# Attention units in a tuned two-model kernel: the values of one unit and the scores of a later one in one piece

**Profiler page.** One profiled execution on the slowest core, in us unless ns is written; L12 is line 12 of the kernel. 1 busy time (PEld: TensorE's weight loads), 2 busy tenths in 40 slices (PEclk: granted clock), 3 DMA queues, 4 the chain that ended last, 5 costly groups with the idle time before them and its releaser, 6 DMA issues.

```text
span 3139.6 us, 36865 instructions
## 1 busy us (share of the span) xinstructions
PE 2954.6 (94%) x15008; PEld 2380.5 (76%) x15008; DVE 1503.1 (48%) x2188; ACT 1019.8 (32%) x1669; POOL 392.0 (12%) x443
## 2 busy tenths in 40 slices
PE   6999999998799999989999799997987999999998
PEld 4778787785688888867887578885765678878886
DVE  6657341425655554265555533337454543443333
ACT  2322222223421221244554422223364442332222
POOL 0210010103600000072330500004000000000000
PEclk8999999999899999999999899998998999999999
DMA  6324221111244433111211243332221223323332
GB/s 243 100 74 147 64 67 44 47 44 37 87 122 127 134 122 108 56 50 55 60 51 47 58 137 129 99 89 69 80 62 61 59 82 96 106 88 94 101 94 74
DMA packets 82264, 271.96 MB, mean 87 GB/s; under 512 B 11439, under 2 KB 14809, under 8 KB 81440
## 3 DMA queue, kind: packets, MB, share of 16 engines
q1 hardware_dynamic: 73008, 245.40, 26.0%
q0 software_dynamic: 7280, 16.68, 1.9%
q10 hardware_dynamic: 1808, 7.53, 0.6%
HBM read 267.36 MB, written 8.95 MB: 88 GB/s over the span
## 4 chain that ended last, share of the span: by engine, by line
PE 81%; DVE 8%; ACT 6%; issue 2%; POOL 2%; DMA 1%; ACTq 0%; DVEq 0%; POOLq 0%
PE bank L613 24%; PE bank L614 23%; PE bank L616 20%; PE bank L618 3%; PE bank L803 3%; PE bank L889 2%; PE bank L879 1%; ACT w_hi L1082 1%; DVE w_lo L1618 1%; DVE h_lat L1762 1%; PE bank L777 1%; PE bank L778 1%; DVE x_lat_lo L1674 1%; DVE small L2019 1%; PE bank L907 1%
## 5 line engine op out<-in xcount | busy, mean ns | idle before, releaser
L613 PE MATMUL bank<-x_lat_hi,w_hi 128*128 128x512 f32 x2032 | 825.8, 406 | 15.5 <-DVE w_lo L1618 15.4
L614 PE MATMUL bank<-x_lat_lo,w_hi 128*128 128x512 f32 x2032 | 797.8, 393 | 0.0
L1618 DVE TENSOR_TENSOR w_lo<-w_raw,w_hi 128x1024 fp32r<-128x1024 f32 (+3 forms) x410 | 483.1, 1179 | 637.7 <-ACT w_hi L1082 636.4
L616 PE MATMUL bank<-x_lat_hi,w_lo 128*128 128x512 f32 x1778 | 697.8, 392 | 0.0
L1082 ACT ACTIVATE w_hi<-w_raw 128x1024 fp32r<-128x1024 f32 (+3 forms) x410 | 400.4, 978 | 450.9 <-PE bank L618 382.0
L613 PEld LDWEIGHTS bank<-x_lat_hi,w_hi 128*128 128x128 f32 x2032 | 384.5, 189 | 125.1 <-issue 34.8
L614 PEld LDWEIGHTS bank<-x_lat_lo,w_hi 128*128 128x128 f32 x2032 | 385.0, 189 | 74.9 <-issue 4.3
L616 PEld LDWEIGHTS bank<-x_lat_hi,w_lo 128*128 128x128 f32 x1778 | 336.5, 189 | 72.8
L613 PE MATMUL bank<-x_ctx_hi,w_hi 128*128 128x256 f32 x864 | 256.5, 297 | 18.6 <-ACT ffn_silu L1106 7.9
L614 PE MATMUL bank<-x_ctx_lo,w_hi 128*128 128x256 f32 x864 | 247.1, 286 | 0.0
L1629 DVE CUSTOM_DVE_ANT_0 dot_out<-w_raw,cond 128x1024 bf16<-128x1024 f32 x176 | 219.8, 1249 | 22.0 <-ACT cond L1570 12.1
(11 more groups left out here) (396 smaller groups left out, 4195.5 us busy)
## 6 DMA issues: line engine op xcount, KB each, us to landing
w_raw<-in_w SPq DMA_DIRECT2D x180, 512.0 KB, 3.6
w_raw<-in_ada SPq DMA_DIRECT2D x88, 512.0 KB, 4.4
w_raw<-in_in SPq DMA_DIRECT2D x62, 512.0 KB, 3.6
w_raw<-in_ret_in SPq DMA_DIRECT2D x48, 512.0 KB, 3.6
w_raw<-in_na_qkv SPq DMA_DIRECT2D x24, 512.0 KB, 3.7
w_raw<-in_w SPq DMA_DIRECT2D x24, 384.0 KB, 3.0
w_raw<-in_ret_out SPq DMA_DIRECT2D x32, 256.0 KB, 2.6
scale_w<-in_ada_scale ACTq DMA_DIRECT2D x4, 1024.0 KB, 14.8
```

The lines of the kernel that those rows point to most:

```text
L613: matmul(o, hi, x[0][:, k, :], start=k == 0, stop=False)
L614: matmul(o, hi, x[1][:, k, :], start=False, stop=False)
L616: matmul(o, lo, x[0][:, k, :], start=False, stop=False)
L1618: tensor_tensor(w_lo[:, slot, 0:n], w_raw[:, i % NRAW, 0:n], w_hi[:, slot, 0:n].bitcast(F32), ALU.subtract).then_inc(s["w_used"], 1)
```

**Starting point.**

| what | before |
|---|---|
| time, median of 3 runs | 3142.36 us (3142.22 to 3143.56) |
| the profiled execution: its time, its span | 3140.89 us, 3139.6 us |
| TensorE busy over the span | 2954.6 us (94%) |
| neighbourhood stretch, 1427 to 1712 us of the span | 285 us, TensorE busy 283.25 us, granted clock 1.00 |
| TensorE waits for weights of softmax (turns, L879): neighbourhood, dilated, block | 1.2 us in 2 waits, 3.3 us in 2, 2.5 us in 2 |
| TensorE waits for copied turns (values, L889) | 8.7 us in 6 waits (dilated and block) |

**Computes.**

```python
# neighbourhood: 16 heads; keys are an 8 x 32 band of latent keys and 256 context keys
s_lat = einsum('bqhd,brnkhd->bhqrk', q * scale, k_band) + bias     # masked to the window
s_ctx = einsum('bqhd,bchd->bhqc', q * scale, k_ctx)
p     = softmax(concat([s_lat, s_ctx], -1), -1)
o     = p_lat @ v_band + p_ctx @ v_ctx                             # then o @ w_out
...
# dilated: per group of heads, softmax((q @ k^T) * scale + bias, masked) @ v, groups joined by their lse
# block ("moba"): softmax((q @ k^T) * scale + bias, causal) @ v
```

**Modification.** The programs of all engines lose the `yield` after a unit's values (for the last unit it stays), so that the values of a unit and what comes next, the scores of the unit after the next or, at the end, the turns of the last unit, are one piece. An attention has 10 pieces where it had 13 (dilated: 14 where it had 17), and the numbers of pieces that each product takes are lowered to match: 4, 5, 4 become 2, 4, 4 in the neighbourhood attention and 5, 5, 3 become 4, 4, 2 in the block attention. The matmuls and vector instructions themselves stay as they are.

```diff
-MOBA_TICKS = {"moba_q": 5, "moba_k": 5, "moba_v": 3}
+MOBA_TICKS = {"moba_q": 4, "moba_k": 4, "moba_v": 2}
+NA_TICKS = {"na_q": 2, "na_k": 4, "na_v": 4}
@@ TensorE, attend
                     values(name, u, v_ready)
-                    yield
+                    if t == len(units):
+                        yield
@@ TensorE, neighbourhood (ScalarE, VectorE and GpSimd likewise)
-                    linear(("na_q", pair), ONLY_LAT, X, x_ready("ln1"), 4)
-                    linear(("na_k", pair), BOTH, X, x_ready("ln1"), 5)
-                    linear(("na_v", pair), BOTH, X, x_ready("ln1"), 4)
+                    linear(("na_q", pair), ONLY_LAT, X, x_ready("ln1"), NA_TICKS["na_q"])
+                    linear(("na_k", pair), BOTH, X, x_ready("ln1"), NA_TICKS["na_k"])
+                    linear(("na_v", pair), BOTH, X, x_ready("ln1"), NA_TICKS["na_v"])
```

More of the change, by code:

```diff
@@ L1431, in neighbourhood @@
                 else:
-                    linear(4)
+                    linear(NA_TICKS["na_q"])
                     evict_q(pair)
-                    linear(5)
+                    linear(NA_TICKS["na_k"])
                     for g in BOTH:
                         evict_k(pair, g)
-                    linear(4)
+                    linear(NA_TICKS["na_v"])
                     for g in BOTH:
@@ L2082, in neighbourhood @@
                 else:
-                    linear(4)
-                    linear(5)
-                    linear(4)
+                    for name in NA_TICKS:
+                        linear(NA_TICKS[name])
                 bg.drain()
```

**Outcome.** About level: a run takes 0.24% more time than it did.

| | before | after |
|---|---|---|
| median of 12 runs each, us | 3142.39 (3140.72 to 3143.57) | 3148.52 (3146.29 to 3155.91) |
| ratio, 95% interval | | 1.0024 [1.0015, 1.0032] |
| profiled execution: time, span, us | 3140.89, 3139.6 | 3151.05, 3149.8 |
| TensorE busy, us | 2954.6 | 2946.7 |

What follows compares the result with a forecast made beforehand. TensorE was taken to bound the kernel where the change acts; 13 to 14 us of waits less 6 us of gain made about 8 us slower, taken as +5 us: 3147 us, range 3137 to 3157.

Steps and rivals of the forecast that it cites:

- The wait in the neighbourhood attention: Last unit's weights take 7.1 us against 6.2 us of TensorE work: about 0.9 us wait in 7 pairs, 6 us.
- the last pair: Last neighbourhood pair, beside the output products: perhaps 1 us more wait.
- The gain of a join: Joining pieces three times in each of 14 attentions, 42 times, saves an estimated 0.15 us each: 6 us.
- The block attention: Wait 3 us above today's 2.5 us: last weights stay behind the next block's split, turns come about 0.7 us earlier.
- Beside the merge: Last block pair, running beside the merge: 2 us of added wait.
- The dilated attention: Dilated attentions: 1.5 us of added wait.
- The rival: Set for the experiments: values-and-scores pieces delay every unit's chain; with last turns apart, 3145 us or more; no chance given.

**Why the prediction was right.**

The prediction was 3147 us, slower, against 3148.5 us measured (6.1 us slower than before, ratio 1.0024 [1.0015, 1.0032]). The main cause of the outcome is the join of the third unit's values with the last unit's turns: TensorE reaches these turns one gap earlier, and the weights of the last unit are not ready. With only this join made, the kernel took 3151.4 us, 10.5 us slower than before; with only this join undone, it took 3130.8 us, 10.1 us faster than before. The cleanest sign is the neighbourhood stage, where the granted clock was alike (TensorE busy at its lower level for 3.4 to 3.7 us in each kernel): 330.0 us before, 332.7 with the change, 336.0 with only this join, 326.1 without it.

Later in the kernel the clock adds to the two differences of about 10 us. In the stages of the dilated and block attentions TensorE was busy at its lower level (1.2 GHz) for 16.1 us before, 16.6 with the change, 23.8 with only the last join and 8.1 with it undone. Half of what these differ by, up to about 4 us of each of the two differences, is an estimate of the clock's part. For the measured 6.1 us the clock is no explanation, since 16.1 and 16.6 us are nearly the same. Why the clock fell in one kernel and not in another is not shown: behind a wait of 2.2 us for the last block weights it fell in the kernel with only the last join, and behind one of 2.3 us at the same place it stayed up in the changed kernel.

- *The wait in the neighbourhood attention.* The prediction put 7.1 us from the end of the last unit's scores to its weights against 6.2 us of other work on TensorE, and so 0.9 us of wait in each of seven pairs. The trace shows 0.80 us in each, and the chain again 7.1 us. For the last pair it put perhaps 1 us more; its waits grew from 1.2 to 2.1 us. The whole attention waits 7.7 us for weights, where it waited 1.2 us.
- *The gain of a join.* It was put at 0.15 us for each of the 42. In the neighbourhood attention the mean came out: the three joins of a pair together give 0.46 us against 0.80 us of wait, which makes a pair 0.34 us longer (36.86 to 37.20 us). But the joins are not alike: with only the two joins of values and scores a pair lasts 0.51 us less (0.25 us each), while the join of values and turns gives 0.06 us, or 0.13 us by the starts of the matmuls. The trace shows why a join of values and scores gains. In the kernel before the scores start 0.1 us later than a product's matmul would, and behind the values the second matmul starts 0.23 instead of 0.12 us after the first; the join takes away one such pair of gaps, and the scores then follow the values with no gap of their own. The turns had no gap ahead of them to lose. The Trainium skill, TensorEngine Tiling (Array Packing), section "Key Properties", says that a change of tiling mode drains TensorE. The gains fit this in kind: products and turns use 128*128, values 128*64, scores 64*128; joining values and scores removes one change of shape (0.25 us), joining values and turns none (0.06 to 0.13 us). That the change of shape is the cause is not shown: behind the turns, where no shape changes, the second matmul also starts 0.20 instead of 0.12 us after the first.
- *The block attention.* Predicted: 3 us of wait more, since its last weights stay behind the next weight block's split while its turns come earlier. In the three pairs beside block products this came out: the low part of the next block, 1.23 us on VectorE, stands ahead of the last weights, and the last turns wait 2.3 us instead of 1.2 in two of the pairs and 0.8 us in the third, where they did not wait before, 2.9 us more in all. The prediction did not have another wait: the turns of the second unit, too, wait 0.7 us in each pair, 2.1 us. With the gains of the joins these pairs take 4.0 us more.
- *Beside the merge.* Predicted 2 us, measured 4.2 us: waits of 1.7 and 1.5 us for weights and 1.2 us for the bank of the values. With only the last join undone 2.9 us remain, so only a part of this belongs to the last join.
- *The dilated attention.* This term had the wrong sign: predicted 1.5 us more, measured 1.4 us less in its stage. The changed kernel does make a new wait there (2.5 us for the last weights of the first pair). But TensorE's longest wait for the second dilated pair's first values tile falls from 8.8 to 4.1 us. ScalarE copies this tile out behind the last piece of the recurrence (10.6 us after the last matmul of the tile's product in the kernel before, 5.9 us after it with the change), and fewer attention pieces bring that piece forward. The wait goes with the number of pieces of a dilated attention: 8.8 us with 17, 4.8 with 16, 3.9 with 15, 4.1 with 14. That it shortens because the recurrence's pieces run earlier is read from the traces and not tried by itself.

So the direction and the main wait were foreseen, and that the number came out within 2 us is in part luck. The terms added up to 8 us, of which 5 were taken because waits may be absorbed; no run shows that. The stages together come to 9.5 us more, with too little foreseen for the block attention and the merge and the wrong sign for the dilated attention. The two profiled executions differ by 7.7 us from the second neighbourhood pair on, somewhat more than the 6.1 us of the medians; before that point the same program differed by up to 4 us between the profiled executions. How the loss divides among the stages is therefore known to a few us. The neighbourhood is known best: 2.7 us in its stage, and with it alone joined the kernel was 3.9 us slower by the medians, ratio 1.0010 [1.0001, 1.0019].

The rival, that pieces of values and scores hold up every unit's chain, fell for the neighbourhood attention: with these pieces kept and the last turns apart, its waits for weights were 1.3 us, about the 1.2 us of the kernel before. In the block attention it holds in part: there the 0.7 us in each pair and 2.9 us beside the merge stay with the last turns apart, and with only the last join made they are gone but for 0.2 us.

**What to carry to other kernels.**

In this kernel work put beside a saturated engine costs a little for every switch (about 0.2 us for a piece of values), so fewer and larger pieces pay, but only while each chain through the other engines still has as many gaps as it needs. Look at the last unit of a software pipeline by itself: it has no successor whose work fills its gaps, and a join can make the engine wait there though joins in the steady state do not, as in the neighbourhood attention. Compare, for each unit, the time from its input to its result on the other engines with the work that stands between on the busy one, and join only where the second is larger. Here the kernel with two joins of three was 10 us faster than before, up to 4 us of it by the clock, where all three lost 6 us; each attention wants its own count, since in the block attention the two joins, too, brought waits.

**What the runs showed that was not expected.**

The joins of one attention are worth unlike amounts: 0.25 us where values (128*64) and scores (64*128) are joined, 0.06 to 0.13 us where values and turns (128*128) are. And the number of pieces acts beyond its own attention: with two joins in each dilated attention (the last turns apart) the stage with the recurrence became 8.4 us shorter than before, where four joins at 0.25 us, the price from the neighbourhood, would give 1 us. Two things in the trace are larger: the wait for the second pair's first values tile is 4.9 us shorter, and TensorE is busy at its lower clock level for 8.1 instead of 16.1 us, an estimated 4 us at most. The two are near each other in time: in the kernel before, the granted clock was at the lower level in the second half of the 8.8 us wait and for 6.0 us of matmuls behind it; where the wait was 3.9 us it fell 1.4 us after it, for 3.4 us.
